# A two-layer decoder trunk: RMS norms at the layer transitions by token tile, sums by a matrix of ones, indexer on 32 rows

## The chip, the cores and the metric

The kernel runs on one NeuronCore of one Trainium2 chip. The time is that of one execution on the device, in microseconds (us); the median of several is compared. All data is float32; the large products are split into high and low halves in the type fp32r.

## The reference, cut to what matters

Two layers (DEPTH = 2) over 256 tokens (T) of 1024 channels (D). Each layer has two places where x is updated and then normed.

```
for l in range(DEPTH):
    mod = silu(c) @ w_ada[l] + b_ada[l]          # sh1, sc1, g1, sh2, sc2, g2
    h = rms_norm(x, norm1[l]) * (1 + sc1) + sh1
    proj = h @ w_in[l]                           # latents, q/k/v, indexer, gates
    merged = sum of three gated attention branches
    x = x + g1 * (merged @ w_out[l])
    h = rms_norm(x, norm2[l]) * (1 + sc2) + sh2
    x = x + g2 * ((silu(h @ w_g) * (h @ w_u)) @ w_down[l])
```

The third branch picks keys by an indexer: 16 heads of 32 channels, `score = sum_h relu(iq_h . ik) * iw_h`, one `ik` for all heads.

## The kernel before, in words

x lies transposed in SBUF: `x_t` holds 8 channel tiles (KT) of 128 channels, each with all 256 tokens, which are two token tiles (TT) of 128. h is kept as `h_hi` and `h_lo` in the same layout. Weights stream from HBM in 73 slabs per layer, 1 MB most of them, through a ring of three: SyncE issues the load of `raw` (L388), ScalarE copies it to `w_hi` (`hi`, L873), VectorE forms `w_lo = raw - w_hi` (`lo`, L1174), TensorE uses both, and the events `hi_ready`, `lo_ready` and `slab_used` pass a slab on. A product takes three matmuls: hi by hi, lo by hi, hi by lo (L479, L480, L481 where weights are stationary and all 256 tokens stream past; L585 to L587, L603 to L605 and L542 to L544 where a token tile is stationary and 368 to 512 weight columns stream). The order on every engine is the order of the code.

The work around the change, in layer l:

- Four slabs of w_out (`S_OUT`), each 4 channel tiles in by 4 out: 48 matmuls of 256 columns a slab. VectorE adds each finished tile to x (L1518).
- norm2: ScalarE squares x (L886), TensorE sums over channels by taking the squares as stationary operand against one column of ones (L506), ScalarE takes the root (L891), VectorE the reciprocal (L1205) and spreads it (L1206), TensorE transposes it (L516), VectorE copies it (L1208) and multiplies x by it (L1215), ScalarE scales and shifts (L900) and rounds to `h_hi` (L905), VectorE forms `h_lo` (L1222).
- Gate and up projections: two slab pairs feed groups 0 and 1 of FG = 11 (`gate_up_tiles`), then groups 2 to 10, each followed by the `down` of the group before it. The last `down` finishes x (L1569).
- norm1 of the next layer, built as norm2, and then `pass A` (L569 to L587), the first columns of w_in, 512 wide.

The indexer's stationary operand is a query tile of 4 heads (`iq_t`, 128 rows), and its moving operand `ikz` holds the key four times, each in its own 32 rows with zeros elsewhere (L1276 copies them, L651 and L652 multiply). These are plain float32 matmuls, of which the profile shows two records each.

The three transitions are: norm2 of layer 0, norm1 of layer 1, norm2 of layer 1. The first norm1 is left as it is.

## Time and profile before

| What | us |
|---|---|
| median of 3 runs | 991.32 (991.14 to 992.78) |
| the profiled execution | 991.47 |
| its span, first to last instruction | 989.3 |
| TensorE matmul busy (share of the span) | 935.7 (95%) |
| TensorE weight load busy | 880.1 (89%) |
| VectorE busy | 694.0 (70%) |
| ScalarE busy | 482.7 (49%) |
| mean granted TensorE clock | 0.976 of full |

Busy times of TensorE are modelled and overlap; what a matmul costs in a stream is read from the distance between two starts. In the timeline a row that ends in xN is N equal instructions merged, its length that from the first start to the last end. PE is TensorE's matmul side, PEld its weight loads, DVE VectorE, ACT ScalarE. The granted clock 1.00 is 2.4 GHz, 0.50 is 1.2 GHz.

### The profile page before, as it was taken

Reading aid. Unit: us, or ns where it says so; the run is one execution under the profiler, and the core shown is the slowest. Engines: PE = TensorE matmul, PEld = TensorE weight load, DVE = VectorE, ACT = ScalarE, POOL = GpSimd, SP = SyncE. Lnnn points to the kernel's source line nnn. Section 1 sums busy time; section 2 is a strip of 40 time slices with the busy share of each in tenths; the row PEclk is TensorE's granted clock in tenths of the full one; section 3 lists DMA queues with packets and bytes.
Section 4 is the critical chain, followed back from the end, with each engine's and each line's share of the span. In section 5 each row is a group of like instructions: output and inputs, shape, how many; then the busy total and the mean of one; then the engine's idle time right before and its main releaser. Section 6 shows DMA issues by size and latency. Waiting matters only on the chain.

```text
span 989.3 us, 15954 instructions
## 1 busy us (share of the span) xinstructions
PE 935.7 (95%) x6744; PEld 880.1 (89%) x6744; DVE 694.0 (70%) x1087; ACT 482.7 (49%) x654; POOL 24.4 (2%) x49
## 2 busy tenths in 40 slices
PE   8998989998998999999989998999989899999998
PEld 6787969976987999999978997898779799999998
DVE  4997889787784656666574797988878555656443
ACT  4554776455445433343463468374553454333341
POOL 1010000000000000000000000000000000000000
PEclk8999999999998999999989999999999789999999
DMA  9979633414652776767545795251454434654541
GB/s 361 384 285 373 238 114 132 171 44 171 255 213 86 256 255 216 280 237 281 181 170 183 273 327 187 92 204 45 172 211 173 171 128 171 218 207 172 178 164 43
DMA packets 29593, 198.31 MB, mean 200 GB/s; under 512 B 3282, under 2 KB 3794, under 8 KB 7507
## 3 DMA queue, kind: packets, MB, share of 16 engines
q1 hardware_dynamic: 23474, 155.22, 43.6%
q0 software_dynamic: 5760, 41.95, 11.5%
q8 instruction: 53, 0.87, 0.3%
q10 hardware_dynamic: 288, 0.14, 0.0%
q14 instruction: 18, 0.14, 0.0%
HBM read 196.24 MB, written 1.05 MB: 199 GB/s over the span
## 4 chain that ended last, share of the span: by engine, by line
PE 62%; DVE 24%; ACT 7%; issue 4%; DMA 3%; ACTq 0%; DVEq 0%
PE bank L479 16%; PE bank L481 16%; PE bank L480 16%; DVE w_lo L1174 7%; ACT w_hi L873 2%; DVE front L1181 2%; DVE score L1346 2%; DMA raw<-in_slabs_dram 2%; DVE acc L1437 2%; PE bank L506 1%; PE bank L586 1%; PE bank L585 1%; PE bank L587 1%; DVE score L1364 1%; ACT acc L1083 1%
## 5 line engine op out<-in xcount | busy, mean ns | idle before, releaser
L1174 DVE TENSOR_TENSOR w_lo<-raw,w_hi 128x2048 fp32r<-128x2048 f32 (+2 forms) x146 | 314.6, 2160 | 138.7 <-ACT w_hi L873 137.1
L479 PE MATMUL bank<-h_hi,w_hi 128*128 128x256 f32 x1216 | 350.8, 289 | 12.1 <-DVE w_lo L1174 6.2
L873 ACT ACTIVATE w_hi<-raw 128x2048 fp32r<-128x2048 f32 (+2 forms) x146 | 262.9, 1806 | 175.0 <-PE bank L481 120.9
L481 PE MATMUL bank<-h_hi,w_lo 128*128 128x256 f32 x1216 | 347.2, 286 | 0.0
L480 PE MATMUL bank<-h_lo,w_hi 128*128 128x256 f32 x1216 | 347.2, 285 | 0.0
L479 PEld LDWEIGHTS bank<-h_hi,w_hi 128*128 128x128 f32 x1216 | 236.5, 194 | 16.7 <-issue 14.9
L480 PEld LDWEIGHTS bank<-h_lo,w_hi 128*128 128x128 f32 x1216 | 236.5, 195 | 0.1
L481 PEld LDWEIGHTS bank<-h_hi,w_lo 128*128 128x128 f32 x1216 | 236.4, 194 | 0.0
L479 PE MATMUL bank<-y_hi,w_hi 128*128 128x256 f32 x480 | 135.6, 282 | 2.2 <-DVE w_lo L1174 2.2
L480 PE MATMUL bank<-y_lo,w_hi 128*128 128x256 f32 x480 | 135.1, 282 | 0.0
L481 PE MATMUL bank<-y_hi,w_lo 128*128 128x256 f32 x480 | 135.0, 281 | 0.0
L479 PEld LDWEIGHTS bank<-y_hi,w_hi 128*128 128x128 f32 x480 | 90.4, 188 | 2.9 <-DVE w_lo L1174 2.6
L1181 DVE CUSTOM_DVE_ANT_0 front<-front,cond,cols 128x1024 f32<-128x1024 f32 x72 | 89.5, 1280 | 4.2 <-DMA front<-in_ada_dram 4.2
L480 PEld LDWEIGHTS bank<-y_lo,w_hi 128*128 128x128 f32 x480 | 90.4, 188 | 0.0
L481 PEld LDWEIGHTS bank<-y_hi,w_lo 128*128 128x128 f32 x480 | 90.3, 188 | 0.0
L1132 ACT ACTIVATE proj<-bank 128x512 f32<-128x512 f32 x22 | 13.1, 595 | 87.2 <-PE bank L481 87.2
L1083 ACT ACTIVATE acc<-acc,small 128x128 f32<-128x128 f32 x64 | 28.6, 449 | 45.1 <-DVE small L1441 45.0
L1528 DVE TENSOR_TENSOR proj<-proj,bank 128x512 f32<-128x512 f32 x22 | 15.1, 687 | 50.5 <-ACT proj L1132 50.5
L585 PE MATMUL bank<-w_hi,h_hi 128*128 128x512 f32 x112 | 43.9, 392 | 1.9 <-DVE h_lo L1222 1.9
L587 PE MATMUL bank<-w_lo,h_hi 128*128 128x512 f32 x112 | 43.6, 390 | 0.0
L586 PE MATMUL bank<-w_hi,h_lo 128*128 128x512 f32 x112 | 43.6, 389 | 0.0
L437 POOL DMA_DIRECT2D front<-in_ada_dram x31 | 16.5, 534 | 746.5 <-DVE mod L1181 464.2
(171 smaller groups left out, 1151.2 us busy)
## 6 DMA issues: line engine op xcount, KB each, us to landing
raw<-in_slabs_dram SPq DMA_DIRECT2D x124, 1024.0 KB, 5.1
front<-in_ada_dram POOLq DMA_DIRECT2D x31, 1024.0 KB, 5.7
acc<-in_ada_dram POOLq DMA_DIRECT2D x9, 1024.0 KB, 5.7
raw<-in_slabs_dram SPq DMA_DIRECT2D x16, 552.0 KB, 4.9
front<-in_ada_dram SPq DMA_DIRECT2D x5, 1024.0 KB, 11.4
raw<-in_slabs_dram SPq DMA_DIRECT2D x6, 768.0 KB, 6.7
proj<-in_ada_dram SPq DMA_DIRECT2D x2, 1024.0 KB, 9.1
x_t<-in_x_dram SPq DMA_DIRECT2D x2, 512.0 KB, 5.3
```

Source lines behind the costliest of these rows:

```text
L479: nc.tensor.matmul(b_out, st_hi, mv_hi, start=start, stop=False, skip_group_check=True)
L480: nc.tensor.matmul(b_out, st_hi, mv_lo, start=False, stop=False, skip_group_check=True)
L481: return nc.tensor.matmul(b_out, st_lo, mv_hi, start=False, stop=stop, skip_group_check=True)
L585: nc.tensor.matmul(o, hh, wh, start=False, stop=False)
L586: nc.tensor.matmul(o, hl, wh, start=False, stop=False)
L587: last = nc.tensor.matmul(o, hh, wl, start=False, stop=(k == KT - 1))
L873: nc.scalar.activation(w_hi[:, n % RING, 0:w], raw[:, n % RING, 0:w], ACT.Copy).then_inc(hi_ready.sem, 1)
L1083: nc.scalar.activation(p_sb[n % 4][:, c0:c1], p_sb[n % 4][:, c0:c1], ACT.Exp, bias=negmax[n % 2][:, t:t + 1], scale=slope, accum_out=rowsu ...
L1174: nc.vector.tensor_tensor(w_lo[:, n % RING, 0:w], raw[:, n % RING, 0:w], w_hi[:, n % RING, 0:w], ALU.subtract).then_inc(lo_ready.sem, 1)
L1181: ins = nc.vector.tensor_tensor_reduce(w, w, cond[:], 1.0, cols[:, l, col:col + 1], ALU.mult, ALU.add, mod[:, l, col:col + 1])
L1346: ins = nc.vector.scalar_tensor_tensor(out=score[:, c0:c1], in0=relu_b[h % 4][:, c0:c1], scalar=wt, in1=score[:, c0:c1], op0=ALU.mult, op1 ...
L1437: nc.vector.tensor_tensor_reduce(p_sb[n % 4][:, c0:c1], bank[4 + n % 2][:, c0:c1], mask[:, c0:c1], 1.0, NEG, ALU.add, ALU.max, rowmax[n % ...
```

## The change

- w_out runs by token tile: `out_tiles(o, t)` streams 128 tokens at a time, so each 256-column matmul becomes two of 128 columns. Slabs 0 and 1 first for token tile 0, then for tile 1; then slabs 2 and 3 in the same way. This holds for all four slabs.
- The gate and up tiles of channels 0 to 3 go by token tile too, and so do the last two `down` groups (9 and 10), in banks 4 to 7 of their own, so that the sums of groups 0 to 8 are added to x earlier (`x_main`).
- The norm goes by token tile: sums by a 128x128 matrix of ones as stationary operand with the squares streaming past (128 columns), which gives the sum in every partition. Root and reciprocal act on 128x128 tiles; the spread, the transpose and its copy go.
- Pass A of layer 1 takes slabs 0 and 1 for token tile 0, then for tile 1. Its matmuls keep 512 columns.
- Indexer: `ik4` holds the key four times, with no zeros; head h uses its 32 rows of `iq_t` and `ik4`. Four copies become one, and a memset of `ikz` goes.
- The output goes out by token tile and half, with a new order in HBM.

```diff
-NORM_BANKS = ((6, 7), (2, 3))
+NORM_BANKS = (6, 7)
+SUM_BANKS = ((2, 6), (2, 3))
+OUT_BANKS = ((6, 7), (0, 1))
+DOWN_BANKS = ((6, 7), (4, 5))
+PAIRS = [(0, 0), (0, 1), (1, 0), (1, 1), (0, 2), (0, 3), (1, 2), (1, 3)]
-        ones = sb("ones", [P, 2])
+        ones = sb("ones", [P, P])
...
+            def tok_sum(l, which, t, ch):
+                pe.wait_ge(tsq_done.sem, tsq_done.at(norm_no(l, which), 2 * t + ch + 1))
+                for k in range(4):
+                    last = nc.tensor.matmul(bank[SUM_BANKS[which][t]][:, 0:P], ones[:, :], tok_x[t][ch][:, k, :],
+                                            start=(ch == 0 and k == 0), stop=(ch == 1 and k == 3))
+                if ch:
+                    last.then_inc(tss_done.sem, 1)
...
-                    nc.tensor.matmul(bank[b][:, 0:P], iq_t[:, h // 4, 0:P], ikz[:, h % 4, 0:P], start=True, stop=True)
-                    nc.tensor.matmul(bank[b][:, P:P + T], iq_t[:, h // 4, P:T], ikz[:, h % 4, :], start=True,
+                    q = slice(32 * (h % 4), 32 * (h % 4) + 32)
+                    nc.tensor.matmul(bank[b][:, 0:P], iq_t[q, h // 4, 0:P], ik4[q, 0:P], start=True, stop=True)
+                    nc.tensor.matmul(bank[b][:, P:P + T], iq_t[q, h // 4, P:T], ik4[q, :], start=True,
                                      stop=True).then_inc(idx_sc.sem, 1)
...
+                def out_tiles(o, t, ms=range(4), ks=range(4)):
                     kh, ch = o // 2, o % 2
                     slot = slab(l, S_OUT + o)
+                    at = slice(t * P, (t + 1) * P)
+                    for k in ks:
+                        for m in ms:
+                            col = 512 * k + m * P
+                            last = passes(bank[OUT_BANKS[t][ch]][:, m * P:(m + 1) * P], w_hi[:, slot, col:col + P],
+                                          w_lo[:, slot, col:col + P], h_hi[:, 4 * kh + k, at], h_lo[:, 4 * kh + k, at],
+                                          kh == 0 and k == 0 and m == 0, kh == 1 and k == 3)
+                    return last
+
+                pe.wait_ge(m_lo.sem, m_lo.at(l, 2))
+                out_tiles(0, 0)
+                out_tiles(1, 0)
+                pe.wait_ge(m_first.sem, m_first.at(l, 4))
+                out_tiles(0, 1).then_inc(slab_used.sem, 1)
+                out_tiles(1, 1).then_inc(slab_used.sem, 1)
+                pe.wait_ge(m_lo.sem, m_lo.at(l, 3))
+                out_tiles(2, 0, ks=(0, 1))
+                pe.wait_ge(m_lo.sem, m_lo.at(l, 4))
+                out_tiles(2, 0, ks=(2, 3)).then_inc(xo_done.sem, 1)
+                out_tiles(3, 0).then_inc(xo_done.sem, 1)
+                tok_sum(l, 1, 0, 0)
+                out_tiles(2, 1, ms=(0, 1, 2))
+                tok_sum(l, 1, 0, 1)
+                out_tiles(2, 1, ms=(3,)).then_inc(slab_used.sem, 1)
+                out_tiles(3, 1).then_inc(slab_used.sem, 1)
+                tok_sum(l, 1, 1, 0)
...
+                for t in range(TT):
+                    for k in range(4):
+                        slot = slab(l, S_FF + k // 2)
+                        tok_ready(l, 1, t, k)
+                        at = slice(t * P, (t + 1) * P)
+                        gate_up_tiles(slot, k, 0, at, k == 0 and t == 0)
+                        last = gate_up_tiles(slot, k, 1, at, k == 0 and t == 0)
+                        if t == 0 and k == 1:
+                            tok_sum(l, 1, 1, 1)
...
+                down_tok(FG - 2, 0, range(KT))
+                pe.wait_ge(glu_lo_done.sem, glu_lo_done.at(l, FG))
+                down_tok(FG - 1, 0, range(4)).then_inc(xd_done.sem, 1)
+                down_tok(FG - 1, 0, range(4, 8)).then_inc(xd_done.sem, 1)
+                down_tok(FG - 2, 1, range(2))
...
-                for r in range(4):
-                    q = slice(32 * r, 32 * r + 32)
-                    nc.vector.tensor_copy(ikz[q, r, :], bank[6][q, 0:T]).then_inc(ikz_done.sem, 1)
+                nc.vector.tensor_copy(ik4[:], bank[6][:, 0:T]).then_inc(ik4_done.sem, 1)
...
+            def x_add(l, row, t, ch, src):
+                at = slice(t * P, (t + 1) * P)
+                for k in range(4 * ch, 4 * ch + 4):
+                    ins = nc.vector.scalar_tensor_tensor(out=x_t[:, k, at], in0=src[:, (k % 4) * P:(k % 4 + 1) * P],
+                                                         scalar=mod[:, l, row + k:row + k + 1], in1=x_t[:, k, at],
+                                                         op0=ALU.mult, op1=ALU.add)
+                ins.then_inc(tx_done.sem, 1)
```

Where the instructions stand, first on TensorE at the end of w_out in layer 0. Before: the last w_out matmuls, the sums of squares (`proj` holds the squares), the transpose of the reciprocal root, and the first gate and up tiles.

```order
1496 L480 MATMUL bank<-h_lo,w_hi 128x256
1497 L481 MATMUL bank<-h_hi,w_lo 128x256
1498 L506 MATMUL bank<-ones,proj 128x1 x8
1499 L516 MATMUL bank<-konst,sel_nd 128x128 x2
1500 L479 MATMUL bank<-h_hi,w_hi 128x256
1501 L480 MATMUL bank<-h_lo,w_hi 128x256
```

After, at the first sum of token tile 0:

```order
1590 L513 MATMUL bank<-h_lo,w_hi 128x128
1591 L514 MATMUL bank<-h_hi,w_lo 128x128
1592 L556 MATMUL bank<-proj,ones 128x128 x4
1593 L512 MATMUL bank<-h_hi,w_hi 128x128
1594 L513 MATMUL bank<-h_lo,w_hi 128x128
1595 L514 MATMUL bank<-h_hi,w_lo 128x128
```

The sums stand between w_out matmuls of token tile 1, no transpose follows, and every split matmul there streams 128 columns where it streamed 256.

On VectorE at the same transition, before (x_t is x, `rstd` the reciprocal root spread over the partitions):

```order
397 L1174 TENSOR_TENSOR w_lo<-raw,w_hi 128x2048
398 L1518 SCALAR_TENSOR_TENSOR x_t<-bank,mod,x_t 128x256 x4
399 L1174 TENSOR_TENSOR w_lo<-raw,w_hi 128x2048
400 L1518 SCALAR_TENSOR_TENSOR x_t<-bank,mod,x_t 128x256 x4
401 L1205 RECIPROCAL small<-small 128x2
402 L1206 COPY sel_nd<-small 128x256
403 L1208 COPY rstd<-bank 128x256
404 L1215 TENSOR_TENSOR proj<-x_t,rstd 128x512 x2
405 L1222 TENSOR_TENSOR h_lo<-proj,h_hi 128x256 x2
```

And after:

```order
397 L1304 TENSOR_TENSOR w_lo<-raw,w_hi 128x2048
398 L1359 SCALAR_TENSOR_TENSOR x_t<-bank,mod,x_t 128x128 x12
399 L1366 RECIPROCAL rstd<-sel_nd 128x128
400 L1370 TENSOR_TENSOR proj<-x_t,rstd 128x512
401 L1359 SCALAR_TENSOR_TENSOR x_t<-bank,mod,x_t 128x128 x4
402 L1377 TENSOR_TENSOR h_lo<-proj,h_hi 128x2x128
403 L1370 TENSOR_TENSOR proj<-x_t,rstd 128x512
404 L1304 TENSOR_TENSOR w_lo<-raw,w_hi 128x2048
405 L1377 TENSOR_TENSOR h_lo<-proj,h_hi 128x2x128
406 L1366 RECIPROCAL rstd<-sel_nd 128x128
```

The reciprocal of tile 0 stands ahead of the last add of tile 1, and the second `w_lo` of the stretch has moved behind the first steps of tile 0.

## Rows read from the trace of the kernel before

**Rows 1.** The page, part 5: a group of TensorE, x is its count.

```profile
L479 PE MATMUL bank<-h_hi,w_hi 128*128 128x256 f32 x1216 | 350.8, 289 | 12.1 <-DVE w_lo L1174 6.2
```

**Rows 2.** Timeline of TensorE, streams of 256 and of 512 columns: start, length.

```profile
280.10 0.28 PE L481 MATMUL bank<-h_hi,w_lo 128*128 128x256 f32 x1
280.22 0.28 PE L479 MATMUL bank<-h_hi,w_hi 128*128 128x256 f32 x1
...
61.15 0.39 PE L585 MATMUL bank<-w_hi,h_hi 128*128 128x512 f32 x1
61.38 0.39 PE L586 MATMUL bank<-w_hi,h_lo 128*128 128x512 f32 x1
```

**Rows 3.** Timeline of the weight loads after a pause, full clock.

```profile
285.99 0.19 PEld L479 LDWEIGHTS bank<-h_hi,w_hi 128*128 128x128 f32 x1 [1.13 <-issue]
286.10 0.19 PEld L480 LDWEIGHTS bank<-h_lo,w_hi 128*128 128x128 f32 x1
```

**Rows 4.** Timeline of the weight loads: transposes of float32 after a pause.

```profile
148.37 0.14 PEld L661 LDWEIGHTS bank<-konst,proj 128*128 128x128 f32 x1 [1.47 <-ACT acc L1046]
...
148.37 0.20 PEld L661 LDWEIGHTS bank<-konst,proj 128*128 128x128 f32 x2 [1.47 <-ACT acc L1046]
```

**Rows 5.** Timeline of TensorE: norm2 of layer 0.

```profile
296.35 1.02 PE L506 MATMUL bank<-ones,proj 128*128 128x1 f32 x8 [1.46 <-ACT proj L886]
297.23 0.36 PE L479 MATMUL bank<-h_hi,w_hi 128*128 128x256 f32 x1
...
301.08 0.95 PE L506 MATMUL bank<-ones,proj 128*128 128x1 f32 x8
...
308.11 0.55 PE L479 MATMUL bank<-h_hi,w_hi 128*128 128x256 f32 x1 [2.87 <-DVE h_lo L1222]
```

**Rows 6.** Timeline of TensorE: norm1 of layer 1.

```profile
496.01 0.39 PE L479 MATMUL bank<-y_hi,w_hi 128*128 128x256 f32 x1 [1.72 <-DVE w_lo L1174]
...
502.69 3.00 PE L506 MATMUL bank<-ones,proj 128*128 128x1 f32 x24
...
509.42 1.62 PE L569 MATMUL bank<-w_hi,h_hi 128*128 128x512 f32 x3 [2.41 <-ACT h_hi L905]
```

**Rows 7.** Timeline of TensorE: norm2 of layer 1.

```profile
778.65 1.02 PE L506 MATMUL bank<-ones,proj 128*128 128x1 f32 x8 [1.46 <-ACT proj L886]
...
785.39 3.70 PE L506 MATMUL bank<-ones,proj 128*128 128x1 f32 x16
...
793.53 0.55 PE L479 MATMUL bank<-h_hi,w_hi 128*128 128x256 f32 x1 [2.88 <-DVE h_lo L1222]
```

**Rows 8.** Stretches: us, busy (x starts) of PE, PEld, DVE, ACT, POOL, granted clock, DMA.

```profile
308.10:313.30 5.20, 5.19 (x24) 5.20 (x25) 3.15 (x7) 4.61 (x12) 0.00 (x0) 0.50 0.00 0
509.40:514.70 5.30, 5.28 (x13) 4.14 (x14) 3.16 (x8) 4.71 (x12) 0.00 (x0) 0.50 0.00 0
793.50:798.00 4.50, 4.46 (x21) 4.50 (x22) 2.73 (x6) 3.90 (x10) 0.00 (x0) 0.50 0.00 0
298.75:301.08 2.33, 2.33 (x23) 2.33 (x22) 0.00 (x0) 0.00 (x0) 0.00 (x0) 1.00 0.79 323
781.12:785.39 4.27, 4.27 (x21) 4.27 (x21) 0.00 (x0) 0.00 (x0) 0.00 (x0) 0.50 0.37 153
```

**Rows 9.** Timeline of TensorE: the last slab of the last layer.

```profile
979.89 0.39 PE L479 MATMUL bank<-y_hi,w_hi 128*128 128x256 f32 x1 [0.51 <-DVE w_lo L1174]
```

**Rows 10.** Groups by shape on VectorE: busy us, mean ns of one.

```profile
L1346 DVE SCALAR_TENSOR_TENSOR score<-acc,proj,score 128x128 f32<-128x128 f32 x30 | 10.5, 351 | 5.7 <-ACT acc L1046 3.2
```

**Rows 11.** Timelines around the key copies: VectorE, then TensorE, then stretches.

```profile
92.95 1.77 DVE L1276 COPY ikz<-bank 32x256 f32<-32x256 f32 x4
...
97.19 0.36 PE L479 MATMUL bank<-h_hi,w_hi 128*128 128x256 f32 x1 [3.23 <-DVE w_lo L1174]
...
98.30:101.70 3.40, 3.40 (x18) 3.40 (x17) 3.40 (x4) 3.40 (x7) 0.53 (x1) 0.50 0.76 244
```

More of the change, by code:

```diff
@@ new lines, in _ @@
+                    pe.wait_ge(rstd_done.sem, 1)
+                    pe.wait_ge(hi_ready.sem, S_A + 1)
+                    pe.wait_ge(hhi_done.sem, 1)
+                    slot = S_A % RING
+                    tiles = [(bank[4 * t + cc][:, :], slice(t * P, (t + 1) * P), slice(512 * cc, 512 * (cc + 1)))
+                             for t in range(TT) for cc in range(4)]
+                    for o, at, col in tiles:
+                        nc.tensor.matmul(o, h_hi[:, 0, at], w_hi[:, slot, col], start=True, stop=False)
@@ new lines, in _ @@
+                    pe.wait_ge(hlo_done.sem, 1)
+                    for o, at, col in tiles:
+                        nc.tensor.matmul(o, h_lo[:, 0, at], w_hi[:, slot, col], start=False, stop=False)
+                    slab(l, S_A)
+                    for o, at, col in tiles:
+                        last = nc.tensor.matmul(o, h_hi[:, 0, at], w_lo[:, slot, col], start=False, stop=False)
+                    last.then_inc(slab_used.sem, 1)
+                else:
+                    for k in range(2):
+                        slab(l, S_A + k)
+                        tok_ready(l, 0, 0, k)
+                        pass_a(k, 0)
+                        if k == 0:
+                            tok_sum(l, 0, 1, 0)
+                            tok_sum(l, 0, 1, 1)
+                    for k in range(2):
+                        tok_ready(l, 0, 1, k)
+                        pass_a(k, 1).then_inc(slab_used.sem, 1)
@@ L590, in _ @@
+                for k in range(2 if l else 1, KT):
+                    slab(l, S_A + k)
+                    if l == 0:
+                        pe.wait_ge(hlo_done.sem, k + 1)
+                    for t in range(TT):
+                        if l:
+                            tok_ready(l, 0, t, k)
+                        last = pass_a(k, t)
                     last.then_inc(slab_used.sem, 1)
@@ new lines, in down_tok @@
+                def down_tok(i, t, ms):
+                    par = i % 2
+                    slot = slab(l, down_slab(i))
+                    for m in ms:
+                        for k in range(2):
+                            at = slice(k * T + t * P, k * T + (t + 1) * P)
+                            col = D * k + m * P
+                            last = passes(bank[DOWN_BANKS[t][m // 4]][:, (m % 4) * P:(m % 4 + 1) * P],
+                                          w_hi[:, slot, col:col + P], w_lo[:, slot, col:col + P], glu_hi[par][:, at],
+                                          glu_lo[par][:, at], i == FG - 2 and m % 4 == 0 and k == 0,
+                                          i == FG - 1 and k == 1)
+                    return last
@@ new lines, in _ @@
+                for t in range(TT):
+                    for k in range(4):
[6 more added lines that the diff above has]
+                            tok_sum(l, 1, 1, 1)
+                        if t == 1 and k % 2:
+                            last.then_inc(slab_used.sem, 1)
@@ L903, in norm_hi @@
[L903 to L916 removed]
+                    act.wait_ge(hlo_done.sem, k - 3)
```

455 lines of the change are left out of this document (250 added, 205 removed).

## Prediction, made before the changed kernel was run

> **What bounds the kernel now.** I read the engine shares first: matmuls busy 95% of the span, weight loads 89%, VectorE 70%, so TensorE is the first suspect. Busy times of matmuls are modelled, so the distance between two starts is what counts. A 256-column matmul of the split products starts 0.12 us after the one before, a 512-column one 0.227 us [rows 2]: columns at 2.4 GHz (0.107 and 0.213 us) and 0.013 us on top. The largest group alone has 1216 such instructions for each of its three passes [rows 1]. In w_out and in down the stream has this distance almost without a break, so there TensorE's own instructions set the end.
>
> The exceptions are the transitions. In the one at 300 us TensorE waits 1.46 us for ScalarE's squares, runs its last sums from 301.08 and starts the next matmul at 308.11 [rows 5]. The two others look alike [rows 6, 7]. After each, the granted clock stands at 0.50, which is 1.2 GHz, for 4.5 to 5.3 us of matmuls, and in the third also during the sums, 781.12 to 785.39 [rows 8]. These are what the change can win.
>
> **Part 1: narrower matmuls, the term that decides.** w_out has 192 matmuls of 256 columns a layer (4 slabs by 48), the gate and up tiles of channels 0 to 3 have 96, the last two down groups 96. All 384 become pairs of 128 columns, 768 a layer, 1536 in all; removed are 768 of 0.12, or 92.2 us.
>
> What does one of 128 columns cost? No fp32r row has fewer than 256 columns. The columns alone would be 0.053 + 0.013 = 0.067 us. But each matmul has its own weight load, also where the next one takes the same weights. After a pause the first load of an fp32r pair and the next one start 0.11 us apart [rows 3]; nothing was in flight, so this is how long 128 stationary columns of fp32r take to load. The transposes load 128 columns in 0.06 (two starts make a row of 0.20 where one is 0.14) [rows 4]; so the short load exists, and fp32r doesn't have it. The sums with a single moving column, where there is nothing but loads, go at (297.23 - 296.35)/8 = 0.11 us [rows 5]. At 256 columns the 0.107 us of columns just hide the load; at 128 they no longer do. I take 0.112 us, between 0.109 and the 0.120 of the 256-column stream. Then 1536 x 0.112 = 172.0, minus 92.2: **+79.8 us**. Bounds: 0.067 gives +10.7, 0.120 gives +92.1. They lie on the path, since these stages are those in which TensorE runs without a break.
>
> The page "TensorE: Matmul & The Clock Gate" of the Trainium skill (Back-to-back issue gap) gives sustained spacings of about 81 ns at 128 columns and about 131 ns at 512. An estimate by that page is 1536 x 0.081 = 124.4 and a term of +32 in place of +80. The trace has 227 ns at 512 columns, so the page's pair doesn't describe this fp32r stream.
>
> **Part 2: sums and norm.** A norm's sums were 16 float32 matmuls of one column, 32 records of about 0.11 us. Now they are 16 of 128 columns with 32 records, still bound by the load: 0. The transposes fall in idle time. VectorE adds x in pieces of 128 columns; by the nearest row (0.351 for 128 against 0.478 for 256 in another line [rows 10]) 32 more of them cost some 0.22 us each over a transition pair, under a TensorE that is longer busy: 0.
>
> **Part 3: what the transitions give back.** With the norm of token tile 0 under the matmuls of tile 1, the waits can go.
> - norm2, layer 0: 1.46 wait; 301.08 to 308.11 is 7.03, of which 16 records of sums take 1.8, so 5.2; and 24 matmuls at the lower clock took 5.2 us instead of 24 x 0.12 = 2.9, so 2.3. Sum 9.0 [rows 5, 8].
> - norm1, layer 1: 1.72 for the last `w_lo`; 502.69 to 509.42 is 6.73 less 24 records, 2.7, so 4.0; 13 matmuls of 512 columns at the lower clock 5.3 instead of 2.9, so 2.4. Sum 8.1 [rows 6, 8].
> - norm2, layer 1: 1.46; 785.39 to 793.53 is 8.14 less 1.8, so 6.3; the same work took 4.27 from 781.12 and 2.33 in layer 0, so 1.9; 21 matmuls 4.5 instead of 2.5, so 2.0. Sum 11.7 [rows 7, 8].
> - the last slab: 0.5 of waiting [rows 9].
>
> Together **-29.3 us**. Does the norm of a tile really fit under the other tile? The half of w_out beside it now has 96 matmuls, 10.8 us. The chain at 128 tokens is at most as long as what TensorE waited for at 256 tokens (7.0 from the last matmul to the next one), but now two slab steps stand in between, `hi` and `lo` of some 2 us each. It fits by a hair; a residue of 0 to 2 us a transition is open and goes to the range. VectorE waits for the root of tile 0 with nothing but the last x add and slab work queued behind, and only the last x add is wanted soon.
>
> **Part 4: indexer.** Four copies of 1.77 us in all become one, about 0.42, so VectorE forms the next `w_lo` 1.3 us earlier. TensorE waited 3.23 us for it, with 3.4 us of the lower clock behind [rows 11]. In layer 1 TensorE waits less there. Both layers: 1.3 for the wait, up to 1.7 for the clock, a little in layer 1; I take **-2 us** (0 to -4). The heads themselves are bound by VectorE's two adds, 0.351 + 0.478 us [rows 10], so loads of 32 rows give nothing more.
>
> **The sum**, against the profiled execution's own time of 991.5 (span 989.3 and 2.2 around it, 0.15 above the median): +79.8 - 29.3 - 2 = +48.5, so 1040.0, and beside the median 1039.8. I say **1039**.
>
> **The rivals.**
> - *A, forecast: the load bounds the narrow matmuls.* 1039. With 0.109 it is 1035, with 0.120 1052, with residues in the transitions up to 6 more, with a larger indexer gain 2 less.
> - *B: at 128 columns fp32r falls to the speed of plain float32*, two records per product as in the sums: 1536 more of 0.112, +172, so 1211. Against it: fp32r shows one record each at 256, 368 and 512 columns, with the same 0.013 on top. For it: every fp32r matmul of the kernel has at least 256 columns, so no row excludes it.
> - *C, the other side: the narrow loads hide.* At 0.067 the term is +10.7, the sum -20.6. But a half of w_out would then last 6.4 us, less than the 7.0 us of the norm chain, so a part of the refund, some 3 us a transition, goes again: about 980. It decides at (92.2 + 31.3)/1536 = 0.080 us a matmul: below that the change wins. Rows 3 and 5 say 0.11, with the load alone.
> - *D: the clock falls within the narrow stages.* The array gets 0.053 us of columns in every 0.112 us, against 0.107 in 0.12. At the lower clock 16 records of sums took 3.70 us, 0.21 to 0.23 each [rows 7], so a narrow matmul would cost 0.1 more. Over w_out and the gate tiles of one layer (576) that is +58, so 1097; over all of them 1193. For it: in all three transitions the clock fell when the columns thinned out. Against it: the thinning there came with waits of several us.
> - *E: loads overlap each other in part*, between the 0.06 of rows 4 and the 0.11 of rows 3, at a spacing near the break-even of C: some 992, no change. Against it: the single-column sums could have shown an overlap of loads and didn't [rows 5]. The page's spacing for 128 columns, cited in part 1, would lead here.
>
> **How the numbers follow.** A 0.73, B 0.11, D 0.07, C 0.06, E 0.03. The predicted time is A's, 1039. The range 1020 to 1110 holds A with its bounds and D for one layer; B, C and E are left out, 0.20. A measurement here tells 0.2% (2 us) from no change. Faster 0.06 (C), same 0.02 (E), slower 0.92 (A, B, D and a part of E).
>
> **What would show it.** The distance of two starts in the 128-column rows of w_out, first of all: 0.11 is A, 0.067 C, 0.08 E, 0.22 B or D (in D with a granted clock of 0.50 in the stretch). Part 3 is right if TensorE has no wait over 1 us between w_out and the gate tiles, and the granted clock stays at 1.00 through the three transitions. Part 4 is right if the wait for `w_lo` ahead of the first gate slab shrinks from 3.2 to about 2 us. The prediction is wrong if w_out doesn't get about 20 us longer in each layer, gate and up 10, and the last down groups 10.

## The result and the profile after

The changed kernel takes 1049.07 us (median of 4, 1044.8 to 1051.3), the kernel before beside it 991.8: a ratio of 1.0573 (95% interval 1.0543 to 1.0602), or 57 us more. The forecast was 1039 in a range of 1020 to 1110. The profiled execution is one of 1049.03, span 1047.0, mean granted clock 0.979. In later comparisons the kernel before had medians of 993.2, so a difference between the changed kernel and a later one is uncertain by some 3 us: by the ratios it comes out up to that much larger than by the medians, and both are given where it matters.

The page of the changed kernel, parts 1, 2 and 5. The matmul side is as full as before (95%), the granted clock as high; there is simply more to do:

```profile
PE 999.9 (95%) x7506; PEld 945.1 (90%) x7506; DVE 705.6 (67%) x1126; ACT 493.7 (47%) x681; POOL 23.6 (2%) x48
...
PEclk9999989999999999999999998899999999999999
...
L512 PE MATMUL bank<-h_hi,w_hi 128*128 128x256 f32 (+1 forms) x1408 | 400.3, 284 | 5.6 <-DVE w_lo L1304 4.2
```

L512 answers to L479 of [rows 1]: the group has 1408 members in place of 1216, and 384 of them now have 128 columns.

The timeline of TensorE in w_out, layer 0, is the answer to [rows 2] for the new size:

```profile
279.90 0.28 PE L512 MATMUL bank<-h_hi,w_hi 128*128 128x128 f32 x1
280.02 0.27 PE L513 MATMUL bank<-h_lo,w_hi 128*128 128x128 f32 x1
280.13 0.27 PE L514 MATMUL bank<-h_hi,w_lo 128*128 128x128 f32 x1
280.24 0.28 PE L512 MATMUL bank<-h_hi,w_hi 128*128 128x128 f32 x1
```

(280.24 - 279.90)/3 = 0.113 us a matmul; half the columns, and nearly the distance of 256.

The transitions of the changed kernel, timeline of TensorE again: norm2 of layer 0 (compare [rows 5]), the wait ahead of channel 4 that follows it, norm1 of layer 1 (compare [rows 6]), norm2 of layer 1 (compare [rows 7]):

```profile
303.58 0.28 PE L514 MATMUL bank<-h_hi,w_lo 128*128 128x128 f32 x1
303.69 1.10 PE L556 MATMUL bank<-proj,ones 128*128 128x128 f32 x8
304.55 0.30 PE L512 MATMUL bank<-h_hi,w_hi 128*128 128x128 f32 x1
...
318.00 0.30 PE L512 MATMUL bank<-h_hi,w_hi 128*128 128x128 f32 x1 [0.70 <-DVE h_lo L1377]
...
341.77 0.55 PE L512 MATMUL bank<-h_hi,w_hi 128*128 128x256 f32 x1 [1.25 <-DVE w_lo L1304]
...
541.53 0.50 PE L601 MATMUL bank<-w_hi,h_hi 128*128 128x512 f32 x1 [1.24 <-DVE h_lo L1377]
...
829.98 0.30 PE L512 MATMUL bank<-h_hi,w_hi 128*128 128x128 f32 x1 [0.70 <-DVE h_lo L1377]
...
853.74 0.55 PE L512 MATMUL bank<-h_hi,w_hi 128*128 128x256 f32 x1 [1.24 <-DVE w_lo L1304]
```

The sums no longer wait, and the wait for the whole norm, 7 us from the last w_out matmul to the first gate tile, is down to 0.70. A wait of 0.96 us in the middle of w_out, in each layer, is gone too (see experiment 4). But three waits of 1.24 or 1.25 are new. Stretches of the same kernel (columns as in [rows 8]): the narrow w_out, the narrow gate tiles, and what stands behind two of those waits:

```profile
270.00:303.60 33.60, 33.60 (x303) 33.60 (x301) 18.47 (x22) 9.02 (x8) 0.00 (x0) 1.00 0.45 158
324.25:340.20 15.95, 15.95 (x146) 15.95 (x145) 7.65 (x11) 12.82 (x23) 0.00 (x0) 1.00 0.22 79
341.80:345.00 3.20, 3.20 (x16) 3.20 (x17) 2.44 (x2) 0.73 (x1) 0.00 (x0) 0.53 0.69 225
541.60:545.00 3.40, 3.40 (x15) 2.83 (x16) 0.93 (x2) 3.34 (x7) 0.00 (x0) 1.00 0.00 0
```

The clock is full through all narrow matmuls and, of these stretches, half only behind the wait ahead of channel 4, as 16 starts in 3.2 us show, where the full clock has 27.

Where the time went, by the start of each stage on TensorE in the two profiled executions, and what the prediction's terms give for the same stretch (its refunds split as the prediction splits them: the lower clock behind a wait belongs to the next stretch):

| Stretch, from its first to the next one's first matmul | before | after | difference | forecast |
|---|---|---|---|---|
| to the first branch product of layer 0 (247.44; 245.63): prologue, pass A and B, indexer, attention | 247.4 | 245.6 | -1.8 | -2 |
| to the first gate/up tile (308.11; 318.00): branch products, w_out, norm2 | 60.7 | 72.4 | +11.7 | 20.0 - 6.7 = +13.3 |
| to pass B of layer 1 (555.52; 580.45): gate/up, down, norm1, pass A | 247.4 | 262.5 | +15.0 | 20.0 - 2.3 - 8.1 = +9.6 |
| to the first branch product of layer 1 (729.75; 757.62): indexer, attention | 174.2 | 177.2 | +2.9 | 0 |
| to the first gate/up tile (793.53; 829.98): branch products, w_out, norm2 | 63.8 | 72.4 | +8.6 | 20.0 - 9.7 = +10.3 |
| to the last matmul (985.57; 1042.88) | 192.0 | 212.9 | +20.9 | 20.0 - 2.5 = +17.5 |
| sum | | | +57.3 | +48.7 |

The norm2 stretches came out better than forecast, the stretches behind them worse, and layer 1 lost 3 us in a place of which the forecast said nothing. The border between the w_out stretch and the next lies differently in the two kernels: the last 8 records of a norm2's sums (0.86 us) now run among the gate tiles, so they count in the later stretch.

### The profile page after: what moved, and what is told of

It reads as the page before. It is cut to its first block, busy times and chain, and to the rows that moved or that the text cites. A ratio compares the mean times of both kernels' runs of the same rounds, so it can differ in the third digit from the quotient of the medians.

```text
span 1047.0 us, 17553 instructions
## 1 busy us (share of the span) xinstructions
PE 999.9 (95%) x7506; PEld 945.1 (90%) x7506; DVE 705.6 (67%) x1126; ACT 493.7 (47%) x681; POOL 23.6 (2%) x48
## 4 chain that ended last, share of the span: by engine, by line
PE 67%; DVE 17%; ACT 9%; DMA 4%; issue 3%; DVEq 0%; ACTq 0%
PE bank L512 19%; PE bank L513 19%; PE bank L514 19%; DVE w_lo L1304 5%; DMA raw<-in_slabs_dram 4%; ACT w_hi L968 3%; DVE front L1311 2%; DVE acc L1604 2%; DVE score L1513 1%; ACT proj L1010 1%; DVE score L1531 1%; PE bank L601 1%; PE bank L602 1%; PE bank L603 1%; PE bank L556 1%
## 5 line engine op out<-in xcount | busy, mean ns | idle before, releaser
L512 PE MATMUL bank<-h_hi,w_hi 128*128 128x256 f32 (+1 forms) x1408 | 400.3, 284 | 5.6 <-DVE w_lo L1304 4.2
L513 PE MATMUL bank<-h_lo,w_hi 128*128 128x256 f32 (+1 forms) x1408 | 397.2, 282 | 0.0
L514 PE MATMUL bank<-h_hi,w_lo 128*128 128x256 f32 (+1 forms) x1408 | 396.9, 282 | 0.0
L512 PEld LDWEIGHTS bank<-h_hi,w_hi 128*128 128x128 f32 x1408 | 272.2, 193 | 9.0 <-issue 6.1
L513 PEld LDWEIGHTS bank<-h_lo,w_hi 128*128 128x128 f32 x1408 | 272.3, 193 | 0.1
L514 PEld LDWEIGHTS bank<-h_hi,w_lo 128*128 128x128 f32 x1408 | 272.2, 193 | 0.0
L512 PE MATMUL bank<-y_hi,w_hi 128*128 128x256 f32 (+1 forms) x544 | 152.4, 280 | 0.0
L513 PE MATMUL bank<-y_lo,w_hi 128*128 128x256 f32 (+1 forms) x544 | 152.3, 280 | 0.0
L514 PE MATMUL bank<-y_hi,w_lo 128*128 128x256 f32 (+1 forms) x544 | 152.2, 280 | 0.0
L512 PEld LDWEIGHTS bank<-y_hi,w_hi 128*128 128x128 f32 x544 | 103.0, 189 | 0.2
L1359 DVE SCALAR_TENSOR_TENSOR x_t<-bank,mod,x_t 128x128 f32<-128x128 f32 x64 | 18.0, 345 | 48.4 <-PE bank L514 48.4
```

Source lines behind the costliest of these rows:

```text
L512: nc.tensor.matmul(b_out, st_hi, mv_hi, start=start, stop=False, skip_group_check=True)
L513: nc.tensor.matmul(b_out, st_hi, mv_lo, start=False, stop=False, skip_group_check=True)
L514: return nc.tensor.matmul(b_out, st_lo, mv_hi, start=False, stop=stop, skip_group_check=True)
L1359: ins = nc.vector.scalar_tensor_tensor(out=x_t[:, k, at], in0=src[:, (k % 4) * P:(k % 4 + 1) * P], scalar=mod[:, l, row + k:row + k + 1], ...
```

## The experiments

All ratios are to the kernel before, run beside each kernel on the same chip; a ratio of 0.001 is 1 us.

### 1. Narrow matmuls alone

```diff
+            def halves(b_out, st_hi, st_lo, mv_hi, mv_lo, start, stop):
+                for t in range(TT):
+                    at = slice(t * P, (t + 1) * P)
+                    last = passes(b_out[:, at], st_hi, st_lo, mv_hi[:, at], mv_lo[:, at], start and t == 0, stop)
+                return last
...
-                            last = passes(bank[4 + 2 * i + e][:, m * T:(m + 1) * T], w_hi[:, slot, col:col + P],
+                            last = (halves if k < 4 else passes)(bank[4 + 2 * i + e][:, m * T:(m + 1) * T], w_hi[:, slot, col:col + P],
```

(and the same `halves` for w_out and for down groups 9 and 10)

> The kernel before with one edit: the 768 matmuls of 256 columns that the change splits (w_out, gate and up of channels 0 to 3, the last two down groups) are each written as two of 128 tokens, in the same order and the same banks. Norms, sums and indexer stay. My theory (the load of 128 fp32r columns sets a distance of 0.112 us) expects 1536 x 0.112 - 768 x 0.12 = +79.8 us over the kernel before, so about 1071, with the waits of the three transitions as large as before. If a part of the 57 us that the change costs comes from its new waits or from the rest of it, and narrowness is cheaper than thought, this kernel would be under 1055. If VectorE and ScalarE fill a part of the longer stages, the waits shrink and it comes out a few us under 1071.

Measured: 1110.6 us, ratio 1.1176 (1.1139 to 1.1213): 117 us, 37 more than the theory. The missing 37 stand in one line of the page, the granted clock in 40 slices:

```profile
PEclk8999999999965799999989999999999559999999
```

Its stretches, layer 0: from the end of w_out into the transition, the narrow gate tiles, the first wide ones, and what follows:

```profile
313.30:326.00 12.70, 12.67 (x60) 12.59 (x59) 0.88 (x2) 0.63 (x1) 0.00 (x0) 0.50 0.06 26
331.00:370.00 39.00, 39.00 (x184) 39.00 (x185) 8.41 (x11) 8.15 (x15) 0.00 (x0) 0.50 0.16 54
370.00:374.00 4.00, 4.00 (x21) 4.00 (x21) 0.22 (x1) 1.91 (x1) 0.00 (x0) 0.50 0.00 0
376.00:390.00 14.00, 14.00 (x119) 14.00 (x119) 9.49 (x10) 5.54 (x5) 0.53 (x1) 1.00 0.62 221
```

and the timeline inside the second:

```profile
340.18 0.41 PE L479 MATMUL bank<-h_hi,w_hi 128*128 128x128 f32 x1
340.40 0.41 PE L480 MATMUL bank<-h_lo,w_hi 128*128 128x128 f32 x1
340.61 0.41 PE L481 MATMUL bank<-h_hi,w_lo 128*128 128x128 f32 x1
```

The narrow tiles of w_out ran at 1.00. The clock fell at 313.2, where the single-column sums of the old norm stand between the last of them. Then the 192 narrow gate tiles ran without a pause at 0.213 us each, nearly double the 0.112, for 41 us, and the clock did not rise; it rose at 374.6, 3 us into the first tiles of 256 columns. The same in layer 1, from 855.9: twice 61.4 us at half clock, where the kernel before has 6.8 and 17.0 in these places. Counting for every start the distance above that of its size at full clock, the low clock costs 63 us in this kernel and 19 before: +44. The sizes themselves give +80, and waits over 0.45 us are 7 shorter. That is the 117.

### 2. Filling the waits

```diff
+            def hold(n):
+                for _ in range(n):
+                    nc.tensor.matmul(bank[4][:, 0:T], kz_t[:, 0, 0:P], kz_t[:, 0, :], start=True, stop=True)
...
+                hold(3)
                 norm_sum(l, 1, 3)
+                hold(4)
                 norm_spread(l, 1)
+                hold(6)
```

Put into the narrow-only kernel:

> The narrow-only kernel (1110.6 us, 117 over before) with the same filling matmuls in its transitions. In its trace the clock falls ahead of norm2 and stays at 0.50 for 61.4 us, twice, through all the narrow gate tiles, and comes back behind the first wide ones. Theory 1: narrow matmuls don't bring the clock down but, once it is down, don't bring it back either; the wait of the transition is what drops it. Then this kernel keeps 1.00 through the gate tiles, and the time falls by some 40 us to 1065 to 1075, the price of narrowness alone (993 + 80) less the filled waits. Theory 2 (rival D of the prediction): the narrow matmuls bring it down themselves; then it falls all the same and the time stays at 1100 or more.

Four executions: 1055.9 us (mean clock 0.994) and 1077.2, 1078.0 and 1078.3 (0.973 to 0.975). All four are far below 1110, but none lies in the 1065 to 1075 of theory 1: three are a little above, one is 9 below. The execution with the profile is that of 1078.3; what the clock did in the one of 1055.9 only its mean tells. Its stretches, layer 0: the last narrow tiles of w_out with the sums and the fillers among them, then the narrow gate tiles; and the gate tiles of layer 1:

```profile
318.00:327.80 9.80, 9.80 (x42) 9.26 (x41) 0.88 (x2) 0.63 (x1) 0.00 (x0) 0.50 0.01 2
334.00:350.00 16.00, 16.00 (x145) 16.00 (x145) 8.41 (x11) 8.41 (x16) 0.00 (x0) 1.00 0.20 67
...
865.00:880.00 15.00, 15.00 (x137) 15.00 (x136) 7.27 (x9) 7.05 (x12) 0.00 (x0) 1.00 0.24 76
```

Even here the clock fell at 314.5, among the sums, so the wait isn't what drops it, as my theory 1 had said; with the fillers of 256 columns it came back before the gate tiles (at 328.2; the first gate tile is at 333.79), and then the same narrow tiles kept it at 1.00. So in these kernels narrow matmuls keep whichever level they find. Theory 2 falls, and so does the wait as the cause of the fall here. The low clock still costs 27 us in this execution, most of it in 13.7 and 20.5 us of half clock at the two norm2 transitions.

Put into the kernel before:

> The kernel before with plain float32 matmuls of 256 columns on a spare bank put into the waits of the three transitions: between the sums, ahead of the transpose of the root and behind it, 13 in a norm2 and 11 in the norm1 of layer 1. They compute nothing that is used. The waits stay; what goes, if activity in the waits keeps the granted clock at 1.00, is the work at the lower clock behind them, 2.3 + 2.4 + 1.9 + 2.0 = 8.6 us by part 3 of the prediction: 993 - 8.6, about 984. If they are too many for the waits, each costs 0.43 us and the gain shrinks to some 3 us. If they don't hold the clock, nothing is gained: 993 or a little over.

Measured: 993.6 us, ratio 0.9995 (0.9967 to 1.0023), single executions from 985.8 to 999.6. The profiled one (989.0) has the mean clock at 0.995; the low clock costs 5 us instead of 19. What was won is lost again, since the fillers ahead of the last sums are too many: from the last w_out matmul to the first gate tile of layer 0 it is 303.92 to 312.11, 8.2 us, against 7.15 before (300.96 to 308.11). No gain that can be told from none.

### 3. Another cut

> The kernel before with the matmuls of w_out alone cut in two, at column 64 and not at 128: 384 of 64 columns and 384 of 192. If the load of the stationary 128 columns sets the distance, both sizes start 0.11 us after the one before, and the time rises by 768 x 0.112 - 384 x 0.12 = 39.9 us to 1033. If columns set it (columns at 2.4 GHz and 0.013 on top), a 64 takes 0.040 and a 192 0.093, the pair 0.133, and the time rises by 5 us to 998.

The edit is `halves` with the slices 0 to 64 and 64 to 256, for w_out alone. Measured: 1033.0 us (two executions, 1032.98 and 1033.03), ratio 1.0400 (1.0375 to 1.0424), 39.8 over the 993.16 beside it; expected 39.9. Its timeline in w_out:

```profile
294.94 0.22 PE L479 MATMUL bank<-h_hi,w_hi 128*128 128x64 f32 x1
295.00 0.28 PE L480 MATMUL bank<-h_lo,w_hi 128*128 128x64 f32 x1
295.11 0.28 PE L481 MATMUL bank<-h_hi,w_lo 128*128 128x64 f32 x1
295.22 0.34 PE L479 MATMUL bank<-h_hi,w_hi 128*128 128x192 f32 x1
295.39 0.28 PE L480 MATMUL bank<-h_lo,w_hi 128*128 128x192 f32 x1
295.50 0.27 PE L481 MATMUL bank<-h_hi,w_lo 128*128 128x192 f32 x1
295.62 0.22 PE L479 MATMUL bank<-h_hi,w_hi 128*128 128x64 f32 x1
...
294.97 0.19 PEld L480 LDWEIGHTS bank<-h_lo,w_hi 128*128 128x128 f32 x1
295.08 0.19 PEld L481 LDWEIGHTS bank<-h_hi,w_lo 128*128 128x128 f32 x1
295.19 0.19 PEld L479 LDWEIGHTS bank<-h_hi,w_hi 128*128 128x128 f32 x1
```

Six matmuls in 295.62 - 294.94 = 0.68 us: 0.113 each on average, three of 64 and three of 192 columns. Their starts are uneven (0.06 behind the first of 64, 0.17 behind the first of 192), but the weight loads (the last rows) start evenly, 0.11 apart, whatever the columns. So the columns don't set the pace here; the load of 128 stationary columns does. That the whole time meets the forecast within 0.1 us is in part luck: the sizes give +39.6 in the profile, while the low clock costs 4 more than before and waits are some 2.5 shorter. The page "TensorE: Matmul & The Clock Gate" of the Trainium skill (LDWEIGHTS) gives a load of columns/1.2 ns, 107 ns for 128; these rows agree within 6 ns, while the 81 ns of its section on the issue gap, weighed in the prediction, is no average distance of an fp32r stream in this kernel.

### 4. The first half of w_out wide

> The changed kernel with slabs 0 and 1 of w_out back at 256 columns (in the banks of before), the second half still by token tile. The norm needs only the second half under it. By the price of 0.112 against 0.12 this gives back 384 x 0.112 - 192 x 0.12 = 20.0 us over both layers, with the same residues in the transitions: 1029. If the narrow first half hid something (late slabs of w_out, merging of the branches), less comes back.

The edit: `out_tiles(0, None)` and `out_tiles(1, None)` stream all 256 tokens. Measured: 1033.2 us, ratio 1.0391 (1.0360 to 1.0422), 16 us under the changed kernel by the medians, 18 by the ratios. In its profiled execution pass A of layer 0 begins 3.4 us later than in the changed kernel's (23.18 against 19.75), ahead of anything the edit touches; from there to the last matmul it is 1004.2 against 1023.1, 18.9 less. The price of 20 is confirmed within a microsecond or two. What is missing is what the narrow first half had hidden. First row of slab 2 of w_out, in the kernel before and in this one:

```profile
286.02 0.36 PE L479 MATMUL bank<-h_hi,w_hi 128*128 128x256 f32 x1 [0.96 <-DVE w_lo L1174]
...
287.34 0.30 PE L512 MATMUL bank<-h_hi,w_hi 128*128 128x128 f32 x1 [0.97 <-DVE w_lo L1303]
```

A wait for `w_lo` of 0.96 stands there in both layers of the kernel before, in both of this one, and in neither of the changed kernel. So the narrow first half buys 1.9 us for its 20.

### 5. The gate tiles wide

> The changed kernel with the gate and up tiles of channels 0 to 3 back at 256 columns, which need both token tiles of h. It saves 384 x 0.112 - 192 x 0.12 = 20.0 us of narrow matmuls over both layers. In exchange TensorE waits for the norm of token tile 1 with nothing to do: some 7 us a layer, and some 2 of lower clock behind it. If these are right it comes out within 5 us of the changed kernel, 1045 to 1050, and the split of the gate tiles has bought just what it costs. If the clock stays and the wait is under 5 us, it is 1035 to 1040.

The edit: the two loops over token tiles become one over channels, `slice(0, T)`. Measured: 1039.3 us, ratio 1.0474 (1.0451 to 1.0497), about 10 under the changed kernel: between the two expectations. Timeline of TensorE in norm2 of layer 0:

```profile
318.17 1.16 PE L556 MATMUL bank<-proj,ones 128*128 128x128 f32 x8 [0.94 <-ACT proj L995]
324.48 0.55 PE L512 MATMUL bank<-h_hi,w_hi 128*128 128x256 f32 x1 [5.15 <-DVE h_lo L1375]
```

The waits are 0.94 and 5.15, 6.1 us where the changed kernel has 0.7, and half clock follows. But the later wait ahead of channel 4 (1.25 and its low clock) is gone. From the first sum to pass A it is 224.5 against 229.1 us in layer 0 (-4.6), from the first sum to the end 221.8 against 227.2 in layer 1 (-5.4). Splitting the gate tiles costs 20.0 and buys 10.0. The wait ahead of channel 4 is a part of that balance, and experiment 6 removes it in another way.

### 6. The wait ahead of channel 4

```diff
-                slots = [slab(l, S_FF + 2), slab(l, S_FF + 3)]
...
-                        last = gate_up_tiles(slots[k // 2 - 2], k, i, slice(0, T), False)
+                        last = gate_up_tiles(slab(l, S_FF + k // 2), k, i, slice(0, T), False)
```

> The changed kernel with one wait moved: ahead of the gate tiles of channel 4 TensorE waits for two slabs, of which it needs the second only from channel 6 on; here it waits for that one there. In the changed kernel the wait is 1.25 us in each layer (for the fourth slab's w_lo, whose w_hi stands in ScalarE's row behind all scaling steps of the norm), with 3.4 us of lower clock behind it that costs 1.4. If this residue is what the forecast of the refunds missed, the time falls by 2.5 to 5 us, to 1044 to 1047. If another operand is as late (h_lo of the pairs 2 and 3), it stays at 1049.

Measured: 1043.3 us (1040.4 to 1044.6), ratio 1.0489 (1.0463 to 1.0515): 5.7 under the changed kernel by the medians, 8 by the ratios. In the timeline the first wide tile now follows the last narrow one at once:

```profile
339.99 0.27 PE L514 MATMUL bank<-h_hi,w_lo 128*128 128x128 f32 x1
340.10 0.34 PE L512 MATMUL bank<-h_hi,w_hi 128*128 128x256 f32 x1
```

Two layers of a gap of 1.4 us above the usual distance and 1.4 of low clock are 5.6. (Half clock doesn't follow this wait in every execution: the profiles of experiment 8 and of the changed kernel with the old indexer, in experiment 7, have the wait and no half clock behind it.) The wait stood there because ScalarE rounds the fourth slab only behind all the scaling of the norm and a table load (`w_hi` at 337.43 in the changed kernel, `w_lo` at 339.37), and TensorE asked for that slab two channels too early.

### 7. The indexer

Alone in the kernel before:

> The kernel before with only the indexer of the change: one copy of the key in place of four, heads on 32 rows. Part 4 of the prediction expects -2 us (0 to -4), about 989.5. The rival, from the trace of the changed kernel: in layer 1 of it TensorE's wait for the third UQ slab grew from 1.24 to 2.5 us and the heads and transposes lost 2 us to a lower clock; if this comes from the indexer, the gain of layer 0 (1.9 us) is given back in layer 1 and the time is 991 to 993.

Measured: 992.2 against 993.2, ratio 0.9985 (0.9967 to 1.0003): -1.5 us, between -3.3 and +0.3. The interval holds the forecast and the rival's 991 to 993 both. In its profile the wait for the third UQ slab of layer 1 (UQ are the three slabs of 384 columns that follow gate slab 1) is 1.57 us, 0.90 before.

Taken out of the changed kernel:

> The changed kernel with the indexer of before (four copies, 128 rows with zeros); the ones are one column read 128 times over, for want of room in SBUF. If the loss of 3 us between gates 0 and 1 and the pair transposes of layer 1 comes from the new indexer, the time falls by 1 to 3 us below that of the changed kernel, to about 1047, and the wait for the third UQ slab of layer 1 is 1.2 us again. If it comes from the rest of the change (the weight stream reaches layer 1 in another phase), that wait stays at 2.5 us and the time rises by the 2 us that the new indexer gains in layer 0, to about 1051.

Measured: 1048.6 us, ratio 1.0550 (1.0516 to 1.0585), against 1049.07: no difference that can be told. The first matmul of the third UQ slab in layer 1, before, in the changed kernel, and in this one:

```profile
603.78 0.45 PE L542 MATMUL bank<-w_hi,y_hi 128*128 128x384 f32 x1 [0.90 <-DVE w_lo L1174]
...
630.14 0.44 PE L588 MATMUL bank<-w_hi,y_hi 128*128 128x384 f32 x1 [2.21 <-DVE w_lo L1304]
...
629.60 0.44 PE L589 MATMUL bank<-w_hi,y_hi 128*128 128x384 f32 x1 [2.14 <-DVE w_lo L1304]
```

The longer wait is there with the old indexer too (and 1.81 us long in experiment 1, which also has the old one), so it isn't the indexer's. Nor is it in every execution: the kernel of experiment 8 runs the very instructions of the changed kernel up to this point, and its profiled execution waits 1.17 and takes 14.2 us from the first UQ matmul to the first head, the changed kernel's 16.9. What makes the slab late in some executions isn't settled. The last cause in the row ahead of it is a transfer (`w_hi` of gate slab 1 at 607.27 waited 4.19 us for `raw`, 3.00 us at the same place before).

What the new indexer gives and takes is seen in layer 0. Below are the wait for gate slab 0 in the changed kernel (compare [rows 11]), the wait for ScalarE's relu among the heads before, and the two such waits in the changed kernel:

```profile
95.31 0.35 PE L512 MATMUL bank<-h_hi,w_hi 128*128 128x256 f32 x1 [1.75 <-DVE w_lo L1304]
...
131.39 0.38 PE L651 MATMUL bank<-ikz,front 128*128 128x128 f32 x1 [2.77 <-ACT acc L1046]
...
128.02 0.57 PE L714 MATMUL bank<-ik,front 32*128 32x128 f32 x1 [4.50 <-ACT acc L1163]
...
140.59 0.37 PE L714 MATMUL bank<-ik,front 32*128 32x128 f32 x1 [2.01 <-ACT acc L1163]
```

And the pair transposes, 16 matmuls that stand behind the last head, before and after:

```profile
148.37 1.97 PE L661 MATMUL bank<-konst,proj 128*128 128x128 f32 x16 [1.07 <-ACT acc L1046]
...
145.01 3.68 PE L724 MATMUL bank<-konst,proj 128*128 128x128 f32 x16 [2.36 <-ACT acc L1163]
```

The wait for `w_lo` falls from 3.23 to 1.75 and its low clock goes: TensorE reaches the UQ slabs 3.4 us earlier (112.00 to 108.65). The heads on 32 rows run beside each other, so TensorE has done them sooner and waits longer for ScalarE's relu: 4.50 and 2.01 in place of 2.77. Half clock is granted from 126.4 to 133.2 and from 143.4 to 150.3, where before it is from 132.4 to 135.8 alone, and the transposes take 3.7 us, where they took 2.0. At gate 2 the lead is 1.8 us. From the first UQ matmul to gate 2 it is 38.1 us in layer 0 of all six profiles with the old indexer, and 39.6 to 40.6 in all seven with the new one and no fillers in the heads. So the new heads cost 1.6 to 2.5 us there. (The wait of 2.36 just ahead of the transposes isn't the indexer's mark: it is 1.14 in five of those seven.)

The same count in layer 1 explains most of what was lost there: 38.1 before, 41.1 in the changed kernel, and 39.3 in the changed kernel with the old indexer. Some 1.2 us of the 3.0 are the late slab, 1.8 the new heads. So layer 0 gains 1.8 us and layer 1 loses 1.8 by the new indexer, which is why the whole kernel's time hardly tells the two apart.

### 8. The last down groups of layer 1 wide

> The changed kernel with the last two down groups of layer 1, behind which no norm comes, at 256 columns into the banks of before. It removes 192 narrow matmuls and adds 96 wide ones: 192 x 0.112 - 96 x 0.12 = 10.0 us, and the end of the kernel loses some 0.5 to 1 us, since the output of token tile 0 no longer leaves early: 1039.5. If the narrow groups hid something there, less comes back.

The edit: in the last layer `down(9)` and `down(10)` as before, and x added over all 256 tokens. Measured: 1039.7 us, ratio 1.0447 (1.0417 to 1.0477), 9.4 under the changed kernel by the medians, 12.5 by the ratios. From the first gate tile of layer 1 to the last matmul the profiles have 201.5 against 212.9 us, 11.4 less, of which some 1.5 is low clock that the changed kernel had behind channel 4 and this execution didn't: about 10, as priced. The split had hidden nothing there that can be seen.

### 9. Fewer fillers, and fillers in the heads

> The kernel before with the new indexer alone and 10 filling matmuls in a norm2, 9 in the norm1 of layer 1, in place of the 13 and 11 that delayed the sums by some 1 us a transition. If the low clock behind the waits costs what the rows say (8.6 us) and the fillers cost about 1 us each transition less than in the run before, the time is 985 to 988, under both kernels. If where the clock falls differs from run to run, as the spread of that run (986 to 1000) hints, the median stays within 2 us of the kernel before and the spread stays wide.

Measured: 992.8 against 993.2, ratio 0.9971 (0.9947 to 0.9995), 984.4 to 996.4. The forecast of 985 to 988 fails, and the other expectation (within 2 us, wide spread) comes out. In the profiled execution (996, one of the slowest) 13.7 us of half clock begin in each layer at the end of w_out, at 295.7 and 783.8, ahead of the first filler; in the profiled execution of experiment 2, with more fillers but the same work ahead of them, none did. The fillers aren't needed for it: the kernel with the new indexer alone, without any, has 17.0 us of half clock from 297.3, and the kernel before 17.0 from 781.0 in its layer 1, but only 6.8 from 306.5 in its layer 0. All of these start around the first sums. What decides between an early and a late fall these runs don't settle.

```diff
+                    if h == 4:
+                        pe.wait_ge(uq_out.sem, uq_out.at(l, 1))
+                        for _ in range(3):
+                            nc.tensor.matmul(bank[0][:, 0:T], kz_t[:, 0, 0:P], kz_t[:, 0, :], start=True, stop=True)
...
+                pe.wait_ge(relu_done.sem, relu_done.at(l, 13))
+                for _ in range(3):
+                    nc.tensor.matmul(bank[4][:, 0:T], kz_t[:, 0, 0:P], kz_t[:, 0, :], start=True, stop=True)
```

> The same with 3 filling matmuls in the wait ahead of the indexer's fifth head and 3 ahead of the pair transposes, in banks that are free there. In the profile with the new indexer alone 17 us a layer of the heads and of what stands behind them ran at the lower clock. If the fillers hold it, up to 3 us a layer come on top: 980 to 984. If the fillers come too late (their banks are freed just when the waits end), nothing changes against the kernel beside it.

Measured: 987.3 us, ratio 0.9944 (0.9913 to 0.9975), 982.3 to 997.0. That is over the 980 to 984 that it was to reach if the fillers held, but 5.5 under the kernel without fillers in the heads. It is 0.6% faster than the kernel before, between 0.3 and 0.9; the only other ratio here whose interval stays under 1 is that of the kernel just above it, 0.3%, between 0.05 and 0.5. Its profiled execution has 27.5 us of half clock against 68.9 in the one without fillers in the heads.

## Why the prediction was right, and where it was short

**Part 1, the narrow matmuls (+79.8).** Right, in mechanism and in size. The distance is 0.112 to 0.113 us, and at that distance the 1536 narrow matmuls less the 768 wide ones make +79 to +81. Experiment 3 shows that it is the load: 64 and 192 columns take the same 0.113. Experiments 4 and 8 give 19 (and a wait of 1.9) and 10 back for 20 and 10 in the profiles. Rivals B, C and E fall with the first rows of w_out. One reading there was wrong without harm: the 0.06 us of the transposes' load is the distance of the first two starts alone; the loads behind them in the same row start 0.11 apart (148.43, 148.54, 148.65), so a short load doesn't show in a stream, and rival E had less for it than its text says.

**Part 3, the refunds (-29.3).** The mechanism was right, the size too large. From the table, the w_out and norm2 stretches gave back 8.3 and 11.4 where 6.7 and 9.7 were forecast, but the stretches behind them 5.0 where 10.4 were forecast in layer 0, and -0.9 where 2.5 were in layer 1. The step that failed is "a residue of 0 to 2 us a transition is open and goes to the range", with zero in the sum. The residue is a wait of 1.25 with 1.4 us of half clock ahead of channel 4 in both layers, 5.7 us in all by experiment 6, and one of 1.24 in pass A of layer 1. A second omission went the other way: the wait of 0.96 in the middle of w_out, in each layer, isn't in the list of refunds and went too. Of the signs that the prediction named, no wait over 1 us came between w_out and the gate tiles (0.70); the clock stayed at 1.00 up to channel 4 and not behind it. I had looked for the delay in the chain of the norm itself, and there it is only 0.70 us; it stood in the weight slab that ScalarE took behind the norm's scaling. Where the prediction speaks of what is queued behind VectorE's wait, ScalarE's queue is missing.

**Part 4, the indexer (-2).** Within the interval of its experiment (-1.5, between -3.3 and +0.3), which holds no gain at all too. Its first half was right: the wait fell to 1.75, where about 2 was named as the sign. The step "loads of 32 rows give nothing more" was wrong: they make TensorE finish sooner and idle longer at a falling clock, which takes 1.6 to 2.5 us from the first UQ slab to gate 2. Of the 2.9 us that layer 1 lost in the profile some 1.8 are these heads and 1.2 a late slab, whose cause isn't settled (experiment 7).

**Part 2 (0).** Not visible: the 8 records of a half tile's sums take 0.86 us (303.69 to 304.55), 0.11 each as before.

**Rival D, the clock.** It didn't come about in the changed kernel, but something near it did in experiment 1: narrow matmuls alone cost 117 us, 44 of it through the clock. The prediction's one reason against it, that the clock had fallen with waits of several us, doesn't hold in experiments 1 to 3, where it fell without any; so that the changed kernel kept its clock is in part luck. D's mechanism was described wrongly too. In these traces narrow matmuls don't bring the clock down; they don't bring it up again once something else has. So the parts of the change aren't a plain sum. With narrow tiles in place, the rest of the change is worth 117 - 57 = 60 us, not the 31 of parts 3 and 4, since in the changed kernel the clock didn't fall between w_out and the gate tiles. Whether the wider sums or the missing waits did that wasn't tried apart.

Added up: 48.7 forecast; -1.6 and -1.7 for the w_out stretches, +5.4 and +3.4 for those behind them, +0.2 and +2.9 for the indexer stretches, together 57.3. Of the first pair 0.96 each is the uncounted wait and 0.86 each the sums moved over the border, less the residue of 0.70; of the second pair 2.8 each is the wait ahead of channel 4 with its clock, 0.86 the same sums, and 1.24 in layer 0's stretch the wait in pass A. What is left of each is within 0.6 us.

## What to carry to other kernels

With a stationary operand of 128 fp32r columns reloaded for every matmul, 128 moving columns cost 0.112 us and 256 cost 0.12, so splitting costs 0.104 us per matmul split, and what is to be hidden must be larger than that sum; here 80 us were paid, and 24 came back in w_out and the transitions (8.3 + 5.0 + 11.4 - 0.9 by the table). Where a split is wanted, make it only for the tiles that have to cover the wait (the first half of w_out bought 1.9 us for 20, the last down groups of layer 1 nothing), and read behind which work on every engine, ScalarE too, the next weight slab is queued. Before a stretch of narrow matmuls, look at what lowers the clock ahead of it, since the stretch itself didn't raise it here.

## What the runs showed that I had not expected

- What TensorE's clock does depends on where it stood. The same 192 narrow gate tiles ran at 1.00 in the changed kernel and in the narrow-only kernel with fillers, and at 0.50 in the narrow-only kernel (0.213 us each for 41 us). The page "TensorE: Matmul & The Clock Gate" of the Trainium skill (What's actually happening) has a busy engine at 2.4 GHz; here an engine that was busy without a gap, but with loads bounding it, stayed at 1.2 GHz until wider matmuls came.
- It can fall without a wait. In experiments 1, 2 and 3 it fell in norm2 of both layers, six times (first at 313.2, 314.5 and 311.1), each time 1.4 to 3.6 us behind the first start of the sums and with no wait ahead; the 8 records of one column are all that tells that stretch from the split w_out tiles before it. The changed kernel's sums, of 128 columns, stand in the same place, and the clock stayed. The sums alone weren't tried.
- Fillers move the spread, not only the mean: the kernel before, beside it, lies between 991.0 and 1001.3, with fillers in its transitions between 985.8 and 999.6. Where the half clock falls differs from execution to execution, so one profile shows such a term only to some microseconds.
- The prologue isn't the same in every execution either: pass A of layer 0 began at 19.6 to 23.2 us.
